# A decoder layer in split fp32: the three eight-product blocks of the down projection become seven-product blocks on a wheel of eight operand slots

**Trace summary.** How to read it: one execution, slowest core, us unless ns; L and a number is a source line. 1 busy time by engine, 2 the same in 40 slices (tenths; PEclk the granted TensorE clock), 3 DMA queues, 4 the chain that set the end, 5 groups by cost and what they waited for, 6 DMA issues and landing times.

```text
span 1601.0 us, 30253 instructions
## 1 busy us (share of the span) xinstructions
PE 1590.6 (99%) x12427; PEld 1542.2 (96%) x12427; DVE 1081.9 (68%) x1463; ACT 559.8 (35%) x852; POOL 703.9 (44%) x512
## 2 busy tenths in 40 slices
PE   9999999999999999999999999999999999999998
PEld 6889999999999999999978999999999999999997
DVE  8757857797793338868965666766666666575766
ACT  4222332222223336333434532333332233352544
POOL 1011534544544444644730324544444443545375
PEclk9999999999999999999999999999999999999999
DMA  6202011431423333474423313533333345472723
GB/s 216 79 1 80 27 54 34 126 96 44 126 82 110 109 106 121 149 242 133 148 91 120 131 41 110 155 105 100 106 104 104 105 124 178 153 239 80 238 107 133
DMA packets 155283, 184.38 MB, mean 115 GB/s; under 512 B 7355, under 2 KB 138035, under 8 KB 155147
## 3 DMA queue, kind: packets, MB, share of 16 engines
q1 hardware_dynamic: 154987, 182.41, 35.7%
q10 hardware_dynamic: 160, 0.04, 0.0%
HBM read 133.74 MB, written 48.72 MB: 114 GB/s over the span
## 4 chain that ended last, share of the span: by engine, by line
PE 95%; DVE 1%; DMA 1%; POOL 1%; issue 1%; SPq 0%; ACT 0%; DVEq 0%; ACTq 0%; POOLq 0%
PE ps L414 91%; PE ps L449 1%; PE ps L526 1%; DMA pre_gain<-in_mix_pre_g 1%; DVE tp L2213 1%; PE ps L669 0%; PE ps L653 0%; PE ps L424 0%; DMA tp_f<-hid_dram 0%; SPq L783 0%; DVE s_bc L2232 0%; POOL ring_lo L1108 0%; POOL ring_lo L1095 0%; PE ps L503 0%; DVE g L2234 0%
## 5 line engine op out<-in xcount | busy, mean ns | idle before, releaser
L414 PE MATMUL ps<-tp,ring_hi 128*128 128x258 f32 x7292 | 1182.9, 283 | 0.5 <-issue 0.3
L414 PEld LDWEIGHTS ps<-tp,ring_hi 128*128 128x128 f32 x7292 | 1010.6, 190 | 0.9 <-issue 0.5
L414 PE MATMUL ps<-tp,ring_lo 128*128 128x258 f32 x3646 | 744.8, 283 | 0.0
L414 PEld LDWEIGHTS ps<-tp,ring_lo 128*128 128x128 f32 x3646 | 571.3, 190 | 0.0
L1095 POOL TENSOR_TENSOR ring_lo<-ring_f,ring_hi 128x512 fp32r<-128x512 f32 (+1 forms) x228 | 328.3, 1460 | 365.1 <-DVE ring_f L1840 212.5
L1095 POOL TENSOR_TENSOR ring_lo<-stage,ring_hi 128x512 fp32r<-128x512 f32 (+1 forms) x199 | 304.7, 1540 | 400.3 <-ACT ring_hi L1240 399.6
L1240 ACT ACTIVATE ring_hi<-ring_f 128x512 fp32r<-128x512 f32 (+1 forms) x228 | 142.6, 627 | 519.9 <-DVE ring_f L1835 196.2
L1240 ACT ACTIVATE ring_hi<-stage 128x512 fp32r<-128x512 f32 (+1 forms) x199 | 122.0, 617 | 121.1 <-PE ps L414 63.5
L1832 DVE TENSOR_TENSOR ring_f<-stage 128x512 f32<-128x512 f32 (+1 forms) x57 | 46.8, 821 | 135.2 <-PE ps L414 82.7
L1853 DVE TENSOR_TENSOR s_a<-ps,s_a 128x516 f32<-128x516 f32 (+1 forms) x58 | 39.8, 686 | 51.9 <-PE ps L414 51.4
L414 PE MATMUL ps<-tp 128*128 128x512 f32 (+1 forms) x384 | 72.0, 340 | 0.0
(11 more groups left out here) (243 smaller groups left out, 1453.9 us busy)
## 6 DMA issues: line engine op xcount, KB each, us to landing
stage<-in_w_in SPq DMA_DIRECT2D x24, 1024.0 KB, 5.9
ht_dram<-ht SPq DMA_DIRECT2D x44, 258.0 KB, 4.2
hid_dram<-hq SPq DMA_DIRECT2D x40, 258.0 KB, 3.1
stage<-in_w_gate SPq DMA_DIRECT2D x10, 1024.0 KB, 6.6
stage<-in_w_up SPq DMA_DIRECT2D x10, 1024.0 KB, 5.3
tp_f<-hid_dram SPq DMA_DIRECT2D x16, 516.0 KB, 5.5
tp_f<-ht_dram SPq DMA_DIRECT2D x16, 516.0 KB, 8.7
stage<-in_w_down SPq DMA_DIRECT2D x8, 1024.0 KB, 7.1
```

The source lines that it names most:

```text
L414: ins = pe.matmul(o, w, xc, start=first and n == 0, stop=last and n == 2)
```

**Old kernel.**

- time, median of 3: 1604.12 us
- span of the profiled execution: 1601.0 us
- TensorE matmul (PE) busy: 1590.6 us, 99%
- TensorE weight load (PEld) busy: 1542.2 us, 96%
- VectorE (DVE) busy: 1081.9 us, 68%
- ScalarE (ACT) busy: 559.8 us, 35%
- GpSimd (POOL) busy: 703.9 us, 44%
- chain that ended last: PE 95%, DVE 1%, DMA 1%

**Task.**

```
x = x + rms_norm(h, mix_post_g)                      # h: the mixer's output
g  = einsum("btd,df->btf", rms_norm(x, ffn_pre_g), w_gate)
up = einsum("btd,df->btf", rms_norm(x, ffn_pre_g), w_up)
f  = einsum("btf,fd->btd", silu(g) * up, w_down)
x  = x + rms_norm(f, ffn_post_g)
```

**Patch.** The block that opens each K range now makes seven products as the others do. The eight slots form a wheel: each range shifts the assignment of operands to slots by one, so that operand p of the next range goes into the slot that product p-1 of the current one has left. Three of the four rows are loaded in each range, where there were four. The splits are reordered to the order of the products, and four of them stand in VectorE's program within the last block of a range (five in the last up block), the others in the first block of the next.

```diff
+D_WHEEL = [5] + SLOTS_B
+SLOTS_D = [[D_WHEEL[(p - n) % 8] for p in range(7)] for n in range(3)]
+D_TOTAL = {1: 0, 3: 1, 4: 2, 6: 3}
+D_ROWS = {0: 0, 2: 2, 5: 3}
-QORDER.update({b: FIRST_HALF_EVEN for b in (B_D, B_D + MP, B_D + 2 * MP)})
...
 # tensor
-                if b in QORDER:
-                    n = (b - B_D) // MP
-                    for i in range(4):
-                        bank_free(r - 1, PLAIN_BANK[i])
-                        half(r, i, PLAIN_BANK[i], lambda q: (t_lo, 8 * n + (2, 1, 3, 5)[q]))
-                    continue
...
+                    if b in (B_D, B_D + MP, B_D + 2 * MP):
+                        pe.wait_ge(t_lo, 7 * ((b - B_D) // MP) + p + 1)
                     product(r, p)
...
 # sync, in the last block before a range
-                    t_load(n, 0, done(r, 0))
-                    t_load(n, 2, done(r, 2))
+                    total_load(n, 1, done(r, 0))
+                    row_load(n, 2, done(r, 1))
...
+                    total_load(n, 3, done(r, 2))
+                    total_load(n, 4, done(r, 3))
...
+                    row_load(n, 5, done(r, 4))
...
+                    total_load(n, 6, done(r, 5))
...
 # scalar
             def t_begin(n, r, nb):
                 s1(r)
+                prepare(nb, 0, 2)
+                t_split(n, 1)
+                prepare(nb, 2, 3)
+                t_split(n, 2)
+                prepare(nb, 3, 5)
+                t_split(n, 3)
+                prepare(nb, 5, 6)
                 t_split(n, 4)
...
+                prepare(nb, 6)
...
 # vector, the last up block
                 hidden(1, 2, c12_done)
+                if last:
+                    t_rest(0, 3)
                 c21(r + 1, hq[:, 2])
...
                 hidden(2, 3, c21_done)
+                if last:
+                    t_rest(0, 4)
                 hidden_total(j, 2, hq)
...
 # vector, blocks of ranges two and three
+            def down_rest(r, ready, count, n=None, first=None):
...
+                if first is not None:
+                    t_rest(first, 4)
                 sums(nb, 0)
                 if n is not None:
-                    t_rest(n, 5)
+                    t_rest(n, 0)
...
                 gather(m, 0, s_b, gs, ready)
+                if first is not None:
+                    t_rest(first, 5)
                 u1(r)
                 u3(r, s_c[:, gs])
                 sums(nb, 1)
+                if first is not None:
+                    t_rest(first, 6)
                 if n is not None:
-                    t_rest(n, 4)
+                    t_rest(n, 1)
...
                 gather(m + 1, 1, s_b, gs, ready)
+                if n is not None:
+                    t_rest(n, 2)
                 c12(r, s_c[:, gs])
                 sums(nb, 3)
...
                 gather(m, 1, s_c, gs, ready)
+                if n is not None:
+                    t_rest(n, 3)
                 dve.wait_ge(ready, count + 2)
                 c21(r, s_b[:, gs])
```

More of the change, by code:

```diff
@@ L30 @@
 SLOTS_B = [4, 0, 6, 1, 2, 7, 3]
+D_WHEEL = [5] + SLOTS_B
+SLOTS_D = [[D_WHEEL[(p - n) % 8] for p in range(7)] for n in range(3)]
+D_FREE, D_P2, D_P5 = D_WHEEL[5], SLOTS_D[2][2], SLOTS_D[2][5]
+D_TOTAL = {1: 0, 3: 1, 4: 2, 6: 3}
+D_ROWS = {0: 0, 2: 2, 5: 3}
 SUM_AT = {1: 1, 3: 2, 4: 3, 5: 4}
@@ L60 @@
     SIDX.append((SIDX[-1] if SIDX else 0) + (b not in QORDER))
-BY_ACT = (0, 1, B_F, B_D)
+BY_ACT = (0, 1, B_F)
 PL_ACT, PL_DVE = [0], [0]
@@ L87, in places @@
         return [3, 4, 5, 6]
-    return [0, 1, 2, 3] if b in QORDER else list(range(7)) if B_UP0 < b < B_D else TURNED
+    return [0, 1, 2, 3] if b in QORDER else list(range(7)) if b > B_UP0 else TURNED
 def freed(b, pos):
@@ L117, in slots_of @@
 def slots_of(b):
-    return SLOTS_A if b < B_B else SLOTS_M if b < B_F else SLOTS_B
+    return SLOTS_A if b < B_B else SLOTS_M if b < B_F else SLOTS_B if b < B_D else SLOTS_D[(b - B_D) // MP]
 def quarter_slot(b, q):
     return SLOT_A[q] if b < B_B else SLOT_M[q] if b < B_F else q + 4
-T_HI = (5, 4, 6, 0, 7, 1, 2, 3)
 V_TILES = [8, 0, 1, 2, 3, 4, 5, 6, 7]
@@ L273, in build @@
         x1_late = [at(f"x1_late{n}", stage_at[0] + n * 4096, [128, D]) for n in range(2)]
-        y_rows = [piece(5, u // 2, u % 2) for u in range(4)] + [t[:, :] for t in x1_late] \
-            + [piece(6, part, 0) for part in range(2)] + [piece(7, 0, 0)]
+        y_rows = [piece(D_FREE, u // 2, u % 2) for u in range(4)] + [t[:, :] for t in x1_late] \
+            + [piece(D_P2, part, 0) for part in range(2)] + [piece(D_P5, 0, 0)]
         SAMPLES = 8
@@ L284, in y_bank @@
             return (4, 2, 0, 5, 3, 1)[v % 6]
-        y_tmp = [piece(7, 1, 0)[:, 512 * n:512 * n + 512] for n in range(2)]
+        y_tmp = [piece(D_P5, 1, 0)[:, 512 * n:512 * n + 512] for n in range(2)]
         def units_on_dve(v):
@@ L332, in raw_home @@
             return tp_f[RAW_SLOT[b]][:, k_odd, RAW_HALF[b]].rearrange("p k c -> p (k c)")[:, 0:D].rearrange("p (k c) -> p k c", c=256)
-        FIRST_SQUARES = (0, 2)
+        FIRST_SQUARES = (0, 1)
         def squares_before(e):
@@ L339, in y_event @@
         def y_event(e):
-            if e < 4:
-                return divmod(QORDER[B_D + 2 * MP][e], 2) + (both,)
             a, b = ((0, 0), (1, 1), (0, 1), (1, 0))[e % 4]
@@ L722, in _ @@
                         pe.wait_ge(ft_lo, (1, 3, 4, 6).index(p) + 1)
-                    if b - 1 in (B_D, B_D + MP, B_D + 2 * MP) and p in (1, 3, 4, 6):
-                        pe.wait_ge(t_lo, 8 * ((b - 1 - B_D) // MP) + (1, 3, 4, 6).index(p) + 5)
+                    if b in (B_D, B_D + MP, B_D + 2 * MP):
+                        pe.wait_ge(t_lo, 7 * ((b - B_D) // MP) + p + 1)
                     product(r, p)
@@ L976, in operand_load, with row_load, total_load @@
                     sp.dma_start(slot_f(s, 1, both, slice(0, kp))[:, gg], src[:, gg, 0:kp, :]).then_inc(counted, 16)
-            def t_load(n, i, free):
+            def row_load(n, p, free):
+                i = D_ROWS[p]
                 sp.wait_ge(hid_saved[i], 16 * K_FIRST[n + 1])
-                operand_load(n, hid_dram[i, n], t_in[i], 4 + i, free)
-            def total_load(n, t, free):
+                operand_load(n, hid_dram[i, n], t_in[i], SLOTS_D[n][p], free)
+            def total_load(n, p, free):
+                t = D_TOTAL[p]
                 sp.wait_ge(ht_saved[t], 16 * (MP + K_FIRST[n + 1]))
-                operand_load(n, ht_dram[t, n], total_in[t], t, free)
+                operand_load(n, ht_dram[t, n], total_in[t], SLOTS_D[n][p], free)
             EARLY = (B_D - 5, B_D + 1, B_D + MP + 1)
@@ L988, in _ @@
                 last = b + 1 in (B_D, B_D + MP, B_D + 2 * MP)
-                if b + 2 < B_END and not last:
+                if b + 2 < B_END:
                     load(b + 2)
@@ L998, in _ @@
                 if last:
-                    total_load(n, 0, done(r, 1))
-                    load(b + 2)
+                    total_load(n, 3, done(r, 2))
+                    total_load(n, 4, done(r, 3))
                 if spills:
@@ L1003, in _ @@
                 if last:
-                    t_load(n, 3, done(r, 5))
+                    row_load(n, 5, done(r, 4))
                 if spills:
@@ L1007, in _ @@
                 if last:
-                    total_load(n, 1, done(r, 3))
-                    total_load(n, 2, done(r, 4))
-                    total_load(n, 3, done(r, 6))
+                    total_load(n, 6, done(r, 5))
                 if spills:
@@ L1022, in _ @@
                     n = EARLY.index(b)
-                    t_load(n, 1, BASE[LAST_RUN[(B_UP0, B_D, B_D + MP)[n]] + 1])
+                    row_load(n, 0, BASE[LAST_RUN[(B_UP0, B_D - 1, B_D + MP - 1)[n]] + 1])
             def x1_load(u):
@@ L1045, in y_store @@
                 sp.dma_start(dst, y_rows[u][0:rows, columns]).then_inc(y_out, 16)
-            sp.wait_ge(prod_done, done(LAST_RUN[B_D + 2 * MP], 3))
+            sp.wait_ge(prod_done, BASE[FIRST_RUN[B_D + 2 * MP]])
             sp.wait_ge(x1_saved, 16 * 9)
@@ L1575, in silu, with t_split @@
                 act.activation(q[:, n], q[:, n], ACT.Silu).then_inc(silu_ready, 1)
[L1577 to L1580, removed]
+            def t_split(n, p):
+                s, ks = SLOTS_D[n][p], slice(0, kps(B_D + MP * n))
+                if p in D_TOTAL:
+                    act.wait_ge(total_in[D_TOTAL[p]], 16 + 32 * (n + 1))
                 else:
-                    act.wait_ge(t_in[s - 4], 16 + 32 * (n + 1))
+                    act.wait_ge(t_in[D_ROWS[p]], 16 + 32 * (n + 1))
                 act.activation(slot(s, 0, both, ks), slot_f(s, 1, both, ks), ACT.Copy).then_inc(t_hi, 1)
@@ L1586, in t_begin @@
                 s1(r)
-                t_split(n, 4)
[L1588 to L1592, removed]
+                prepare(nb, 0, 2)
[5 more added lines that the diff above has]
+                prepare(nb, 5, 6)
+                t_split(n, 4)
+                prepare(nb, 6)
             for j in range(1, J):
@@ L1597, in _ @@
```

(103 more changed lines are left out.)

**Predicted.** TensorE was taken to set the time (matmuls busy 1590.6 of 1601.0 us). Stalls of 13 to 18.6 us less 7.8 us of saved work gave 5 to 11 us slower; taking 7 gave 1611 us, range 1601 to 1618.

**After the run.** The kernel now needs 0.92% more time.

The changed kernel takes 1618.92 us (median of 4 runs, 1618.47 to 1619.18) where the kernel before took 1604.26 us: 14.7 us slower, a ratio of 1.0092 with a 95% interval of 1.0078 to 1.0105. It was forecast slower, at 1611 us in a range of 1601 to 1618; the time is 0.9 us above that range.

A forecast was written before the change was run, and what follows sets the result against it.

The forecast's parts named there:

- the gain of 7.8 us: Three plain blocks of eight products become blocks of seven, 2.12 + 2 x 2.83 us: 7.8 us less TensorE work.
- VectorE's queue as the brake: At three seams between K ranges, added weight sums and splits delay VectorE; TensorE waits, 5.7 us in the second-to-third seam.
- the total of the stalls: TensorE's stalls over three seams: about 7, 5.7 and 5.7 us, summed as 18.6, or some 13 at shortest splits.
- a stall was counted at its own length: At the seams, TensorE's stalls entered the sum as 13 to 18.6 us, with only 7.8 us of work taken off.
- loads lose three transfers and have room: Loads make three transfers fewer and have room; no time was put on them.
- the choice within the sum: Stalls of 13 to 18.6 us less 7.8 us give 5 to 11 us slower; 7 was taken.

The follow-up runs named there:

- light splits: Changed kernel with the 21 down low-part splits on VectorE made for one k pair only: 1595.16 us, ratio 0.9946 to the kernel before.
- the kernel with two stalls filled: Changed kernel with 14 and 26 extra matmuls, later written over, put into two stalls of the second and third ranges: 1616.98 us, ratio 1.0084.

**Why the direction was right and the size was not.**

**The main cause.** VectorE has more work at each of the three seams between K ranges than TensorE gives it time for, and TensorE waits. With the low-part splits of the down operands made for one k pair only (0.7 us in place of 2.3 us at the median), as many matmuls and the same loads, the changed kernel took 1595.2 us in place of 1618.9 us. The stalls fell from 17.0 us to 1.25 us, and the half-clock stretches of the down blocks went with them.

**Right: the gain of 7.8 us.** It was summed as three products, 2.12 + 2 x 2.83 us. TensorE has 66 matmuls fewer, and with all stalls removed (light splits, and the weights' load later) the kernel took 1593.8 us, 9.7 us under the kernel before, 1.9 us more than the term.

**Right: VectorE's queue as the brake.** The prediction put VectorE's instructions in order through each seam, with 2.6 us a split, 1.1 a gather and 0.7 for the rest, and had TensorE wait for them. Seven of the eight stalls, all but the one on `u2`, are of this kind: on low-part splits and on `c21` (late loads lengthened some of them, as said below). The eight-product blocks had been the slack: in them VectorE could lag, since they asked for four adds or none where a seven-product block asks for seven combining passes, and the block before them needed no weight sums.

**Met by luck: the total of the stalls.** Forecast were 7 us from up to down, 5.7 us from first to second range and 5.7 us from second to third (18.6 us in the sum, though these add up to 18.4), or 13 us at the shortest splits; measured were 4.3, 7.0 and 5.75 us, 17.0 in all. But the forecast took the loads to be on time. With the weights' load put back behind two operand loads, which comes nearer to that, the seams had 4.3, 3.3 and 3.0 us, 10.6 in all: the queue alone was counted too high, even at its low end of 13, and the late loads made up for it.

**Wrong: a stall was counted at its own length.** The sum had no term for TensorE's clock. The granted clock fell to 0.50 or 0.51, so from 2.4 to 1.2 GHz, behind four of the eight stalls (of 3.18, 3.21, 2.04 and 3.55 us), for 3.4 us each, which costs an estimated 6.8 us. The stalls of 17.0 us less 7.8 are 9.2 us, which would be about 1613 us, inside the range; with 6.8 us of clock it is 16.0 us, and the profiled runs differ by 16.5 us. The Trainium skill ("TensorE: Matmul & The Clock Gate", Part 1: The HAM clock gate) says that this gate passes half or all of the array's clock pulses by how busy TensorE has been lately, with no step between. The traces agree: 0.50 to 0.51 in the fallen stretches, 1.00 around them.

**Wrong: "loads lose three transfers and have room".** The number of loads was right and their order was missed. In the last block before a range the changed program asks for the weights two blocks on first, and that request waits until the current block's weights are split. The first operand was asked for at 1407.59 us and used from 1417.19 us; VectorE sat 4.6 us idle before its split, with `u2` queued behind it, and TensorE stalled for 3.2 us. With the weights' load put back behind two operand loads ScalarE began on the operand at 1411.15 us, the stalls fell from 17.0 to 10.6 us and the kernel took 1610.8 us, inside the range. That is 8.1 us less, yet still 7.3 us slower than before, so the load's order is a second cause and not the main one. The stall on `u2` was in no term of the forecast.

So two terms that the sum put at nothing, the clock and the loads' order, carried the time out of the range; without either of them it would have stayed inside, by the estimate for the clock and by the run for the loads. That the kernel with the weights' load later took the very 1611 us of the forecast is luck too: its stalls were under the forecast's, and the half clock, some 6 us by TensorE's busy time (1588.2 us, against 1582.2 with light splits as well), filled the gap.

**Open: the choice within the sum.** From a sum of 5 to 11 us the prediction took 7, leaning to the shortest splits (2.3 us). The mean split of four k pairs was 2.64 us, but no run shows that the mean is the better term: with the load later the mean was 2.73 us, and the stalls were still only 10.6 us.

**What to carry to other kernels.**

Before a slack stretch of TensorE's work is optimised away, ask which other engine was catching up in it, and lay that engine's queue through the new, shorter stretch instruction by instruction. That finds where TensorE will wait; here it did not give the size, as the stalls came to 10.6 us with the loads nearly on time where 13 to 18.6 us were summed. Price the rest apart. Where the result is a stall of some 2 us or more in a stretch that TensorE fills, allow for the clock as well: here four falls added an estimated 6.8 us to 17.0 us of stalls. And when a loop's requests are reordered, look at what each one waits for: a request that waits holds up all those behind it in the same program, which here cost 8.1 us.

**What the runs showed of the hardware that was not expected.**

- Stalls of a few us inside a stretch that is otherwise full already bring the half clock: a stall of 2.04 us was the shortest with a fall behind it, and none of 1.78 us or less had one. It isn't certain: in the kernel with two stalls filled, one stall of 3.19 us had none. A fall lasted 3.4 us, or 6.8 us in two cases: behind a stall of 3.03 us in that kernel and behind one of 3.34 us in the kernel with the weights' load later (matmuls at half rate from 1436.45 to 1441.8 us). What decides between these was not settled.
- A split of 2064 columns took 2.3 us or up to 3.4 us, and what GpSimd was doing as it began goes with the difference. In the changed kernel the split at 1436.70 us found GpSimd at work on an instruction that had begun at 1436.19 us and ended 1.23 us into the split, and took 3.40 us. The split at 1443.00 us found GpSimd idle and took 2.29 us, though GpSimd began 0.22 us later and was busy from then on; it was GpSimd's instruction that took long, 3.22 us.

```profile
1436.70 3.40 DVE L2366 TENSOR_TENSOR tp<-tp_f,tp 128x2064 fp32r<-128x2064 f32 x1
...
1443.00 2.29 DVE L2366 TENSOR_TENSOR tp<-tp_f,tp 128x2064 fp32r<-128x2064 f32 x1
1443.22 3.22 POOL L1090 TENSOR_TENSOR ring_lo<-ring_f,ring_hi 128x512 fp32r<-128x512 f32 x1 [0.70 <-DVE ring_f L1816]
```

  All 21 down splits of the changed kernel follow this: seven began with 0.6 to 1.25 us of a GpSimd instruction left and took 0.5 to 1.1 us longer than the rest, and the other fourteen found GpSimd idle. The Trainium skill ("SBUF — State Buffer", SBUF: two separate sides) says that VectorE and GpSimd share a pair of ports under an exclusive lock, which also holds for a VectorE instruction with two inputs in SBUF against a GpSimd instruction that reads SBUF: whichever starts first keeps it for its whole instruction, and the other is blocked. The splits are of that form and the trace agrees; no run here took GpSimd's work away to show it as the cause.
